# A token mixer and ConvFFN kernel on eight cores: the mixer's loads, norms and small matmuls in another order

## The diff under test

Loads: the first block of x, then the constants, then the other blocks; the small rows come behind them. The first weights are requested once the first block has landed. The blocks of the second group wait each for a slot of weights, three blocks of the third for the last slot, three of the fourth are requested before the stores of group 0. The weights of the pooling and of the output projection are requested later, at pair 6.

Norms: the statistics and scaling of a block stand at the beginning of a pair on ScalarE and VectorE, ahead of the pair's own work, and the transpose comes a pair later (in group 0 partly in the same pair). In group 0 the large matmuls of a pair come ahead of the small rows' ones, and the same holds for the first up-projection.

```diff
@@ -38,8 +38,9 @@
 NXD = 3
 KORDER2 = (4, 5, 6, 7, 0, 1, 2, 3)
 KEARLY = 19
-XTURN = {1: 0, 3: 1, 5: 2, 6: 3}
-XSTAT = {0: 0, 2: 1, 4: 2, 5: 3}
+
+XTURN = ({2: 0, 4: 1, 5: 2, 6: 3},) + 2 * ({2: 0, 3: 1, 5: 2, 6: 3},)
+XSTAT = ({2: 0, 3: 1, 5: 2, 6: 3},) + 2 * ({1: 0, 2: 1, 4: 2, 5: 3},)
 
 C_G1, C_G2, C_PS, C_CW, C_FW, C_FB, NCST = 0, 8, 16, 20, 32, 164, 208
 
@@ -292,7 +293,7 @@
             if name == "ys":
                 return hbuf[2][0:NSF, :]
             n = seq(name)
-            return {"x": hbuf[n % 3][:], "h": HB[n % 3], "y": hbuf[n % 2][:]}[name[0]]
+            return {"x": hbuf[3 if n == 3 else n % 3][:], "h": HB[n % 3], "y": hbuf[n % 2][:]}[name[0]]
 
         def ahead(t, i):
 
@@ -336,7 +337,6 @@
 
             def in_small(p):
 
-                e.wait_ge(*l_slot[p](p))
                 if p == 0:
                     e.wait_ge(*turned("x0s"))
                 if ("turn", 7) in emptied:
@@ -381,9 +381,9 @@
 
             def in_proj(t):
                 for p in range(8):
+                    in_main(t, p)
                     if t == 0:
                         in_small(p)
-                    in_main(t, p)
                     if t == 1:
                         if p == 2:
                             turn_pool()
@@ -391,8 +391,8 @@
                             fold(p - 3)
                     if t >= 2 and p < 2:
                         turn(f"h{t - 2}_{p + 2}", 6 + p)
-                    if t < 3 and p in XTURN:
-                        i = XTURN[p]
+                    if t < 3 and p in XTURN[t]:
+                        i = XTURN[t][p]
                         turn(ahead(t, i), 6 if t == 0 else 6 + i % 2)
 
             def token_block(lhsT, n, w, ks, first, last, u):
@@ -448,8 +448,6 @@
                 emptied["turn", 7] = x3_new(j)
 
             def up_proj(H):
-                if H == 0:
-                    up_small(0)
                 for j in range(NFF):
                     s = 3 + (H * NFF + j) % NUP
                     w = wslot[s]
@@ -465,8 +463,8 @@
                             ins = feat(w, half, h2T, slice(t * TW, (t + 1) * TW), bank(2 * u + i))
                         ins.then_inc(*up_mm.now(H, j, half))
                         give(u, f_tap2(H, j, half))
-                        if half == 0 and H == 0 and j + 1 < NFF:
-                            up_small(j + 1)
+                        if H == 0 and (half == 0 or j == 0) and j + 1 < NFF:
+                            up_small(j + (j + half > 0))
                     if H == 0 and j < 2:
                         turn(f"h3_{j + 2}", 6)
 
@@ -499,9 +497,9 @@
                         give(u, added_s("d"))
 
             e.wait_ge(*made_ident())
-            turn("x0s", 7)
             for i in range(4):
                 turn(f"x0_{i}", 6 + i % 2)
+            turn("x0s", 6)
             in_proj(0)
             in_proj(1)
             out_proj(0)
@@ -522,7 +520,7 @@
                 e.wait_ge(*landed)
                 if name == "hs":
                     e.wait_ge(*turned_ps("x0s"))
-                elif name[0] in "xh" and name != "x0s" and seq(name) >= 3:
+                elif name[0] in "xh" and name not in ("x0s", "x0_3") and seq(name) >= 3:
                     m = seq(name) - 3
                     e.wait_ge(*turned_ps(f"{name[0]}{m // 4}_{m % 4}"))
                 elif name[0] == "y" and name != "ys":
@@ -533,8 +531,10 @@
                         e.wait_ge(*turned_ps("x3_3"))
                 elif name == "ys":
                     e.wait_ge(*turned_ps("x3_3"))
-                elif name == "h0_0":
+                elif name in ("h0_0", "h0_1"):
                     e.wait_ge(*scaled("x0s"))
+                elif name == "h0_2":
+                    e.wait_ge(*turned_ps("x0_3"))
                 e.activation(out=normed(name), in_=source(name), func=AF.Square,
                              accum_out=ss_all[0:r, n:n + 1]).then_inc(*squared.now(name))
                 e.wait_ge(*squared(name))
@@ -638,6 +638,8 @@
 
             def in_proj(t):
                 for p, pair in enumerate(PAIRS):
+                    if t < 3 and p in XSTAT[t]:
+                        stats_x(ahead(t, XSTAT[t][p]))
                     if pair[0][0] == "u":
                         post_uu(t, p)
                     elif pair[0][0] == "gc":
@@ -647,8 +649,6 @@
                             wp_scaled()
                         elif 3 <= p <= 6:
                             fold(p - 3)
-                    if t < 3 and p in XSTAT:
-                        stats_x(ahead(t, XSTAT[p]))
 
             def out_proj(t):
                 for i in range(4):
@@ -719,18 +719,21 @@
                     e.activation(out=EsV[:, :, j, :], in_=t[:, :, 1024:1026], func=AF.Copy).then_inc(*f_saved.now(H, j))
 
             def up_proj(H):
-                if H == 0:
-                    small_new(0)
-                    small_tap0(0)
                 for j in range(NFF):
                     tap0(H, j, 0)
+                    if H == 0 and j == 0:
+                        small_new(0)
+                        small_tap0(0)
                     head(H, j)
                     if j > 0:
                         tail(H, j - 1)
+                    if H == 0 and j == 0:
+                        tap0(H, j, 1)
                     if H == 0 and j + 1 < NFF:
                         small_new(j + 1)
                         small_tap0(j + 1)
-                    tap0(H, j, 1)
+                    if H == 1 or j > 0:
+                        tap0(H, j, 1)
                     if H == 0:
                         small_silu(j)
                 tail(H, NFF - 1)
@@ -743,9 +746,10 @@
                         stats("ys", added_s("d"))
 
             e.wait_ge(*made_consts())
-            stats("x0s", l_xs())
+            e.activation(out=rs_all[:, 51:52], in_=epst[:], func=AF.Sqrt)
             for i in range(4):
                 stats_x(f"x0_{i}")
+            stats("x0s", l_xs())
             e.wait_ge(*l_cst())
             in_proj(0)
             in_proj(1)
@@ -880,30 +884,25 @@
             def in_proj(t):
                 for p in range(8):
                     j = p // 2
+                    if t < 3 and p in XSTAT[t]:
+                        scale(ahead(t, XSTAT[t][p]))
                     if p % 2 == 0:
                         cv(t, p)
-                        if p == 6 and t < 3:
-                            turn(ahead(t, 3))
-                    elif p == 1:
-                        if t >= 2:
-                            turn(f"h{t - 2}_2")
                     elif p == 5:
                         pool(t, 1)
                         pool(t, 0)
-                    else:
+                    elif p != 1:
                         gate(t, p)
-                    if t >= 2 and p == 2:
-                        turn(f"h{t - 2}_3")
-                    if t < 3 and p in XSTAT:
-                        scale(ahead(t, XSTAT[p]))
+                    if t >= 2 and p < 2:
+                        turn(f"h{t - 2}_{p + 2}")
+                    if t < 3 and p in XTURN[t]:
+                        turn(ahead(t, XTURN[t][p]))
                     if p % 2 == 0:
                         taps(t, j)
                     if p == 3:
                         pool_far(t, 3)
                     if p == 4:
                         pool_far(t, 2)
-                    if t < 3 and p in XTURN and p != 6:
-                        turn(ahead(t, XTURN[p]))
 
             def add_out(t, i):
                 u = where("out", t, i)
@@ -957,15 +956,17 @@
                                        op0=ALU.mult, op1=ALU.add).then_inc(*f_tap2.now(H, j, h))
 
             def up_proj(H):
-                if H == 0:
-                    small_taps(0)
                 for j in range(NFF):
+                    if H == 0 and j == 0:
+                        small_taps(0)
                     up_taps(H, j, 0)
                     if H == 0 and j in (1, 2):
                         turn(f"h3_{j + 1}")
-                    if H == 0 and j + 1 < NFF:
+                    if H == 0 and 0 < j < NFF - 1:
                         small_taps(j + 1)
                     up_taps(H, j, 1)
+                    if H == 0 and j == 0:
+                        small_taps(1)
                     if H == 0:
                         if j == 0:
                             e.wait_ge(*made_zeros())
@@ -994,14 +995,14 @@
                         add_small("d")
                         finish("ys")
 
-            scale("x0s")
+            scale("x0_0")
             e.wait_ge(*l_cst())
-            turn("x0s")
-            scale("x0_0")
             for i in range(1, 4):
                 scale(f"x0_{i}")
                 turn(f"x0_{i - 1}")
             turn("x0_3")
+            scale("x0s")
+            turn("x0s")
             in_proj(0)
             in_proj(1)
             out_proj(0)
@@ -1132,12 +1133,12 @@
                         if p % 2 == 0:
                             small_conv(p // 2)
                         if p == 3:
```

(28 more changed lines are left out.)

## The program it belongs to

```python
def _layer(x, prev_pool, prev_conv, prev_ffn, start_pos, ...):
    h = _rmsnorm(x, norm_mix)
    proj = h @ w_in                       # (B,T,POOL_W+3*CONV_W), 1024 -> 2048
    u, gb, gc, v = ...                    # 512 columns each
    d, new_pool = _multi_scale_pool(u, prev_pool, start_pos)   # trailing means over 2/4/8/16, minus u
    a = jnp.einsum('btgc,gcd->btgd', d, w_pool).reshape(Bn, T, POOL_W) * pool_scale
    conv, new_conv = _causal_dwconv(gc * v, prev_conv, conv_w)
    b = gb * conv
    x = x + jnp.concatenate([a, b], axis=-1) @ w_out
    h = _rmsnorm(x, norm_ffn)
    up = h @ w_up                         # 1024 -> 5632
    upc, new_ffn = _causal_dwconv(up, prev_ffn, ffn_conv_w)
    upc = upc + ffn_conv_b
    val, gate = upc[..., :D_FF], upc[..., D_FF:]
    x = x + (jax.nn.silu(gate) * val) @ w_down
```

## Baseline

| what | value |
|---|---|
| time, median of 2 runs | 751.56 us (750.49 to 752.62) |
| the profiled execution, its own time | 752.01 us |
| its span on the slowest core (core 5) | 750.3 us (the cores: 744.5 to 750.3) |
| busy: TensorE, VectorE, ScalarE, GpSimd | 687.1, 448.3, 322.7, 185.3 us |
| from 25 to 30 us: TensorE busy | 5.00 of 5 us |
| from 60 to 75 us: TensorE, VectorE, ScalarE busy; granted clock | 11.02, 11.96, 4.49 of 15 us; 0.77 |
| from 140 to 160 us: the same | 11.86, 8.10, 6.06 of 20 us; 0.74 |
| from 160 to 180 us: the same | 14.65, 16.18, 7.22 of 20 us; 1.00 |
| from 240 to 260 us: the same | 15.34, 11.24, 11.83 of 20 us; 1.00 |
| DMA share from 15 to 60 us | 1.01 to 1.06 |

### Profiler output for the unedited kernel

The page is one execution under the profiler, slowest core; times in us unless marked ns, Lnnn a source line. Parts: engine busy times, 40 slices in busy tenths (PEclk is TensorE's granted clock), DMA queues, the critical chain, the costliest instruction groups (busy, mean ns, idle before and its releaser), DMA issues.

```text
span 750.3 us, 11562 instructions; the slowest of 8 cores (744.5 to 750.3 us)
## 1 busy us (share of the span) xinstructions
PE 687.1 (92%) x3704; PEld 324.9 (43%) x3704; DVE 448.3 (60%) x592; ACT 322.7 (43%) x626; POOL 185.3 (25%) x283
## 2 busy tenths in 40 slices
PE   1877879597999799999999999999999999999995
PEld 1433334333544344444444444444444444444442
DVE  2467474547574568888888804225777777752222
ACT  4324443532625656666656522112555454432111
POOL 3183400220140023535343310000433443230000
PEclk9998999889999999999999999999999999999998
DMA  7998201630566776888444603333444445001431
GB/s 192 200 223 218 68 1 57 208 103 19 174 122 172 225 170 128 149 143 142 81 64 78 112 13 126 113 113 105 95 83 83 67 76 85 1 3 37 161 112 57
DMA packets 22776, 82.08 MB, mean 109 GB/s; under 512 B 2923, under 2 KB 3435, under 8 KB 22589
## 3 DMA queue, kind: packets, MB, share of 16 engines
q0 software_dynamic: 9360, 35.26, 28.3%
q1 hardware_dynamic: 13357, 46.08, 18.5%
HBM read 98.19 MB, written 18.40 MB: 155 GB/s over the span
## 4 chain that ended last, share of the span: by engine, by line
PE 81%; DVE 6%; issue 4%; ACT 4%; DMA 3%; SPq 1%; DVEq 0%; ACTq 0%
PE PS L320 50%; PE PS L401 27%; ACT hbuf L538 2%; DMA regX<-xp 2%; PE PS L333 2%; PE PS L445 2%; DMA cst_sb<-cst 1%; DVE hbuf L774 1%; DVE regY L869 1%; DVE regY L815 1%; DVE regX L912 1%; DVE regY L820 1%; ACT rs_all L541 1%; DVE regY L794 1%; DVE h2T L794 0%
## 5 line engine op out<-in xcount | busy, mean ns | idle before, releaser
L320 PE MATMUL PS<-h2T,slots 128*128 128x512 bf16 x1408 | 309.6, 380 | 0.1
L320 PEld LDWEIGHTS PS<-h2T,slots 128*128 128x128 bf16 x1408 | 136.4, 98 | 162.1 <-issue 2.5
L701 ACT ACTIVATE regZ<-PS,cst_sb 128x1024 f32<-128x1024 f32 x88 | 106.1, 1206 | 132.6 <-PE PS L320 132.4
L401 PE MATMUL PS<-regY,regX 128*128 128x512 bf16 x704 | 154.2, 379 | 0.0
L951 DVE SCALAR_TENSOR_TENSOR regZ<-PS,cst_sb,regZ 128x1024 f32<-128x1024 f32 x88 | 113.0, 1284 | 58.9 <-ACT regZ L708 21.3
L1172 POOL TENSOR_TENSOR regX<-regZ 128x1024 bf16<-128x1024 f32 x44 | 87.7, 1993 | 192.2 <-ACT regZ L717 192.2
L320 PE MATMUL PS<-regY,slots 128*128 128x512 bf16 x512 | 123.3, 400 | 0.0
L956 DVE SCALAR_TENSOR_TENSOR regZ<-PS,cst_sb,regZ 128x1024 f32<-128x1024 f32 x88 | 113.0, 1284 | 6.3
L401 PEld LDWEIGHTS PS<-regY,regX 128*128 128x128 bf16 x704 | 68.9, 98 | 84.8
L320 PEld LDWEIGHTS PS<-regY,slots 128*128 128x128 bf16 x512 | 51.4, 103 | 61.9 <-issue 11.7
L538 ACT ACTIVATE hbuf<-slots 128x1024 bf16<-128x1024 f32 x16 | 16.9, 1057 | 126.3 <-DVE slots L988 126.3
(11 more groups left out here) (108 smaller groups left out, 478.4 us busy)
## 6 DMA issues: line engine op xcount, KB each, us to landing
slots<-w_str POOLq DMA_DIRECT2D x52, 512.0 KB, 6.4
regX<-xp SPq DMA_DIRECT2D x32, 512.0 KB, 9.1
x1d<-regX SPq DMA_DIRECT2D x16, 512.0 KB, 3.1
slots<-x1d SPq DMA_DIRECT2D x16, 512.0 KB, 3.3
yp<-slots SPq DMA_DIRECT2D x16, 512.0 KB, 2.6
regY<-w_down POOLq DMA_DIRECT2D x11, 512.0 KB, 6.2
regX<-w_out POOLq DMA_DIRECT2D x1, 2048.0 KB, 23.7
stf_sb<-st_ffn SPq DMA_DIRECT2D x1, 704.0 KB, 6.5
```

The source lines that it names most:

```text
L320: ins = e.matmul(out, lhsT=w[:, k, half * 128:(half + 1) * 128], rhs=rhsT[:, k, cols], start=k == 0, stop=k == 7)
L401: ins = e.matmul(bank(2 * u + half)[0:n, :], lhsT=lhsT(k), rhs=w[:, k, half * 512:(half + 1) * 512], start=k == first, stop=k == last)
L701: e.activation(out=t[:, h, 2:1026], in_=unit(where("up", H, j, h)), func=AF.Identity, scale=cc(C_FW + 3 * c), bias=cc(C_FB + c)).then_inc( ...
```

## Timing with the edit

The edit saved 3.2% of the run time.

The changed kernel takes 727.23 us (median of 2 runs, 726.52 to 727.94) against 751.56 us; the ratio is 0.968 with a 95% interval of 0.961 to 0.975. Executions in which the cores of one die showed a lower granted clock than the others, and which took longer for it, are left out of all times and ratios. The profiled execution has a span of 724.7 us on its slowest core (core 4), 25.6 us less than before.

The account below looks back on a forecast made before the run. Mixer and start were taken as bound by latency chains across engines. Start 5, groups 0 and 1 7, group 2 10, up-projection 2, clock 3, less 3, made 24 us off 751.6: 727 us, range 717 to 741.

Parts of the forecast that it names:

- waits before transposes: Largest item, TensorE standing before transposes: 23.2 us in 13 waits for a scaled block, 7.8 us for one turned block.
- The 7.8 us wait goes entirely, since its block is requested earlier: VectorE caught on an x block requested behind group 0's stores, landing after 6.26 us; requested a group earlier, wait goes entirely.
- Group 2, 10 of 13 us: In group 2 of the mixer, 10 us of 13 us of TensorE's waits were to go.
- The discount for VectorE as the next limit: 3 us taken off the gain: VectorE, 16.18 of 20 us busy at 160 to 180 us, would pace some pairs.
- Groups 0 and 1, 7 of about 13 us: In groups 0 and 1 of the mixer, 7 us of about 13 us of waits were to go.
- the strongest reason for no gain: Saturated DMA queues, later output weights stopping TensorE before folding, PSUM held back: waits change place, near 753 us; within 2% 0.18.
- Start, 5 us: At the start, constants loaded second land some 5 us sooner than 13.43 us; 5 us gain taken.
- Before the first up-projection, 2 us: Of the 2.9 us TensorE waits before the first up-projection, 2 us were to be gained.
- from about 270 us on TensorE never waits: Behind about 270 us TensorE never waits, so only the mixer and the start can give time.
- Clock, 3 us: After long waits 16 large matmuls take 5.56 against 3.62 us; two or three such spells go, 3 us gained.

## Looking back

### Why the forecast time was right, and which of its steps were not

The forecast was 727 us and the kernel takes 727.2 us, but the single terms were off by up to 7 us and made up for each other, so that the total came so close is luck; that most of the gain would come from waits before transposes was right.

**The main cause.** The gain comes from where a block's norm and transpose stand in the order of the engines' work, above all in the projection of the third group. Before, a block's square and root stood on ScalarE behind the pair's own work, and its scaling on VectorE behind those. From the end of a pair's matmuls to the block's transpose that chain took 4.75 us, and TensorE had 3.45 us of matmuls to cover it. With the order of before put back for groups 1 to 3, everything else as changed, the kernel takes 748.0 us (0.993 of before, against 0.968), so this order carries 19 of the 24 us by the ratios (21 us by the medians of runs made at different times): 15.1 us in the projection of the third group (45.3 against 30.3 us), 3.5 us in that of the second. Its two parts were tried apart. Norms of the last three blocks ahead of their pair's work: 7.6 us in that stage. First block transposed a pair later and the earlier transposes emptied out of PSUM ahead of the taps: 6.9 us. They add, since each removes waits of its own. The Trainium skill, on its page "PSUM — Partial Sum Buffer", section "Engine vs sequencer instructions", says that the queues of ScalarE, VectorE and GpSimd are strictly first in, first out; the trace agrees: with the old order ScalarE squares the block at 151.35 us, after the tap at 150.54 us, though the block had landed at 104.5 us.

**"The 7.8 us wait goes entirely, since its block is requested earlier": wrong mechanism.** The chain of waits of before named the load of 6.26 us, because it came last there. With the early request alone the kernel takes 0.997 of its time before: 5.2 of the 7.8 us stay, now behind the norm's chain and two taps on VectorE that stood ahead of the copy which empties the PSUM bank. The converse run shows the same: with the new order and the late request the kernel is at 0.969 of before, and only 1.6 us are waited for that block on the slowest core, nothing on four of the eight. The request is worth 2.8 us of the stage with the old order; with the new one 2.4 us on the slowest core, and 0.3 us by the median of the cores. The forecast had taken the whole wait as the load's price.

**"Group 2, 10 of 13 us": direction right, size too small.** In the projection of the third group all 13.5 us of waits went, and with them 2.2 us of slow clock behind the longest: 47.1 us became 30.3 us, 16.9 us. The discount for VectorE as the next limit was wrong here: it was busy 24.9 of the 30.3 us and held TensorE nowhere.

**"Groups 0 and 1, 7 of about 13 us": too large.** In the projections of the first two groups, group 0 gave 2.8 us and group 1 lost 0.3 us, 2.5 us together. In group 1 the new order did gain, and what the forecast had named as the strongest reason for no gain took it back: the output weights are requested at 65.6 us instead of 45.3 us, take 23.9 us to land, and TensorE stands 6.5 us before the first folding, with a slow spell of the clock behind it. With the request back at its old place that stage took 33.3 us, 7.5 us less than in the changed kernel and 7.2 us less than before the change. The kernel gained little or nothing by it (725.5 us, 0.963 of before against 0.968, with intervals that overlap): group 0 grew by 3.7 us on the slowest core (2.2 us by the median of the cores), and the ConvFFN by 3.1 us, without a wait and at a lower granted clock, which is not shown to come from this edit. In group 0 a chain that the forecast did not look at holds the rest back. GpSimd sums windows for the large and for the small rows one after the other, from 33.9 us to 56.5 us. Before the change it was done at 56.7 us and ScalarE came for the result later than that; now the first large matmul comes 3.2 us earlier, but GpSimd's sums end only 0.2 us earlier, and ScalarE stands 3.5 us for them in pair 5. With the sums of the small rows cut short that wait vanished and group 0 took 1.6 us less (1.3 us by the median of the cores), though the kernel was no faster; so GpSimd is shown as one hold on this stage, not as all of it.

**"Start, 5 us": 3.2 us.** The constants landed after 3.1 us instead of 9.9 us, more than was hoped, but then the fourth block of x set the start: in the chain of waits it takes 11.38 us and lands at 14.3 us, later than the constants did before (13.43 us). Its norm and transpose and those of the small rows follow, up to the first large matmul at 21.4 us. By the median of the cores the start gained 4.4 us.

**"Before the first up-projection, 2 us": 4.8 us in the stages ahead of it.** The wait of 2.9 us went in full, the small matmuls of 0.8 us moved behind the large ones and so into the ConvFFN, and a wait of 1.8 us on another norm became 0.8 us. The ConvFFN took 1.6 us more: it has those small matmuls now, and the wait at its third pair grew from 1.6 to 2.9 us, with a slow spell behind it. That wait stood at 278.8 us before, so the forecast's "from about 270 us on TensorE never waits" was not quite so; behind it TensorE waits in neither kernel.

No run put the order of the start, of group 0 or of the first up-projection back alone, so what these gained is read from the timelines only.

**"Clock, 3 us".** The slow spells went where the waits went: the granted clock over the projection of the third group rose from 0.89 to 1.00, and the 2.2 us that this gave are in the 16.9 us above. In group 0 it went from 0.90 to 0.93; in group 1 it fell from 0.96 to 0.92, with the new wait for the output weights.

### What to carry to other kernels

A wait that a load ended may have another chain right behind it: before pricing it, follow what would have ended it a moment later, or take the load away alone. When one engine's step hides a chain across others, compare its length (here 3.45 us of matmuls) with the chain from the same event (here 4.75 us): the difference is the wait on every round, and it goes by putting what needs nothing from this round ahead of what does. Ask of each request that is moved later whether its landing, not its issue, still comes ahead of its first use: 2 MB requested 20 us later made TensorE stand 6.5 us here. When stages are compared, fix their borders by the program's order: one merged row of the timeline before the change (48 matmuls in 12.0 us) held the end of one stage and the start of the next.

### What the runs showed of the hardware

VectorE's operations with two inputs in SBUF took far longer while GpSimd was adding. A timeline of VectorE in the changed kernel shows the same tap, 128 x 512 in float32, with GpSimd idle and then during its additions (33.92 to 39.06 us and 39.71 to 43.66 us):

```profile
31.41 0.75 DVE L827 SCALAR_TENSOR_TENSOR regY<-regY,cst_sb 128x512 f32<-128x512 f32 x1
32.08 0.29 DVE L831 SCALAR_TENSOR_TENSOR regZ<-regZ,cst_sb 128x80 f32<-128x80 f32 x1
...
36.56 1.37 DVE L778 TENSOR_SCALAR hbuf<-regX,rs_all 128x1024 bf16<-128x1024 f32 x1
...
38.90 1.23 DVE L798 TENSOR_TENSOR regY<-PS,cst_sb 128x1024 bf16<-128x1024 bf16 x1 [0.22 <-PE PS L334]
...
41.42 1.35 DVE L827 SCALAR_TENSOR_TENSOR regY<-regY,cst_sb 128x512 f32<-128x512 f32 x1
42.69 1.07 DVE L831 SCALAR_TENSOR_TENSOR regZ<-regZ,cst_sb 128x80 f32<-128x80 f32 x1
```

0.75 us becomes 1.35 us, and the small tap of 0.29 us becomes 1.07 us; the copy out of PSUM with the gain takes 1.23 us in the midst of it, as elsewhere (1.22 us). The Trainium skill, on its page "SBUF — State Buffer", section "SBUF: two separate sides", says that an operation of VectorE with two inputs in SBUF and one of GpSimd that reads SBUF exclude each other for the length of an instruction; the trace agrees with the lengthened taps. The scaling of a block to bf16, which reads one tensor, took 1.37 us there instead of 0.75 us as well. So a chain on GpSimd costs VectorE's chain time too.

The clock came down towards its lower level of 1.2 GHz in spells behind many, not all, of the longer waits: sixteen matmuls took 5.97 us after a wait of 5.16 us, but 3.62 us after one of 2.23 us and also after one of 3.66 us. Which wait is followed by a slow spell changed from kernel to kernel, and this moved up to 2.4 us from stage to stage without a cause in the kernel's own order. Without any wait, the granted clock was 0.81 in stretches of 4 to 5 us in the profiles of four kernels measured at one time, on up to eight cores; in the ConvFFN of one of them four such stretches made up a mean of 0.94 over 60 us, and that stage took 3.1 us more.
